# A streaming-encoder layer on eight cores: three streams per pair of blocks, and the sample tokens at the start

## What was changed

The block that held the sample becomes block 0 and goes first. `bg` is cut into three streams, each with its own place in the merge: `front` (norm, projections, keys, queries; 19 steps), `lru` (convolution, gates, scan; 14 steps) and `mix` (output, mix, norms; 12 steps). While pair p attends, `mix` ends pair p-1 (or the sample), `lru` runs pair p and `front` pair p+1; before, front and recurrence of pair p+1 stood in one line. `HOLDS` lists when a stream's steps hold one of the two PSUM banks that the streams share, and `order` keeps the others off it meanwhile. The sample attention runs ahead of pair 0, beside the fronts of the sample, of the block PRE and of pair 0; its cached quarters go round three places in V and KT rather than four, and one of the 16 casts of FFN weights is issued after each quarter's last use. FFN tile 0 is that of the sample (one block, whole tile beside pair 1), tiles 1 to 8 are of two pairs; tile 8 (pairs 14 and 15) runs alone at the end. `xl_s` and `krc` now lie in the hidden layer's memory.

```diff
+SAMPLE, PRE = -2, -1
+NA = 19
+NLRU = 14
+NMIX = 12
+def blocks_of(q):
+    return [0] if q == SAMPLE else [1] if q == PRE else [2 * q + 2, 2 * q + 3]
+def quarter_place(n):
+    return 8 + 8 * (n % 3)
+HOLDS = {
+    "a": {1: (0, 2), 3: (1, 4), 5: (1, 7, 0, 8), 8: (1, 10), 9: (0, 10), 11: (0, 12, 1, 12), 13: (0, 14, 1, 14), 15: (0, 16, 1, 16), 17: (0, 18, 1, 18)},
+    "b": {3: (0, 4, 1, 5), 6: (0, 7, 1, 8)},
+    "m": {1: (0, 2), 3: (0, 7, 1, 7), 10: (0, 11)},
+}
 def order(*streams):
...
+            take = HOLDS.get(name[0], {}).get(step, ())
+            if any(held[b] and held[b][0] != n for b in take[0::2]):
+                continue
...
-def run_program(start, fg, fg_sample, bg, ff):
+def run_program(start, fg, fg_sample, front, lru, mix, ff):
     start()
-    for tok, i in order(("a", 0, NBG, 0.0, 0.7), ("b", 0, NBG, 0.35, 1.0)):
-        bg(i, PRE if tok == "a" else 0, None)
+    for tok, i in order(("as", 0, NA, 0.0, 0.24), ("ap", 0, NA, 0.215, 0.42), ("f", 0, len(SAMPLE_STEPS), 0.25, 1.0),
+                        ("bs", 0, NLRU, 0.27, 0.5), ("bp", 0, NLRU, 0.5, 0.72), ("a0", 0, NA, 0.44, 0.94)):
...
     for p in range(NOWN):
-        streams = [("f", 0, 4 * p + 6, 0.0, 1.0), ("b", 0, NBG, 0.0, 1.0)]
-        if p >= 2:
+        streams = [("f", 0, 4 * p + 6, 0.0, 1.0), ("m", 0, NMIX, 0.0, 0.33), ("b", 0, NLRU, 0.04, 0.8)]
+        if p + 1 < NOWN:
+            streams.append(("a", 0, NA, 0.08, 1.0))
+        if p == 1:
+            streams.append(("w", 0, NUP + NDN, 0.0, 1.0))
+        elif p > 1:
             streams.append(("w", 0, NUP, 0.36, 1.0) if p % 2 == 0 else ("w", NUP, NDN, 0.0, 1.0))
...
-    for tok, i in order(("f", 0, len(SAMPLE_STEPS), 0.0, 1.0), ("b", 0, 12, 0.0, 0.2), ("w", 0, NUP + NDN, 0.2, 1.0)):
...
-    for i in range(12):
-        bg(i, None, SAMPLE)
+    for i in range(NMIX):
+        mix(i, NOWN)
     for i in range(NUP + NDN):
         ff(i, 8)
 def tile_blocks(k):
-    return 2 if k < 8 else 1
+    return 2 if k else 1
...
     def fg_sample(tok, st, i):
-        if st < 3 and tok in ("u", "d") and i >= 9 and (i - 9) % 8 == 0:
-            cache_load(st + 1, (i - 9) // 8)
+        if tok in ("u", "d") and i >= 9 and (i - 9) % 8 == 0:
+            n = 4 * st + (i - 9) // 8
+            pool.wait_ge(s["s_PV"], SBASE[st] + 8 * ((i - 9) // 8) + 8)
+            if n + 3 < 16:
+                cache_load(n + 3)
+            pool.dma_start(out=t.wff_bf[2 * n:2 * n + 2], in_=t.w_ffn[2 * n:2 * n + 2]).then_inc(s["d_wscr"], 16)
```

More of the change, by code:

```diff
@@ L46, in sample_steps @@
             out.append(("u", st, i))
[L47 to L52, removed]
+            n = 4 * st + i // 8 + 1
+            if i % 8 == 3 and n < 16:
+                out.append(("k", n // 4, n % 4))
         out += [("d", st, NB + 1), ("d", st, NB + 2), ("n", st, 0), ("t", st, 0)]
@@ L57 @@
 SAMPLE_STEPS = sample_steps()
-SUSE = {("u", u): u for u in range(UBASE[16])}
-SFREE = [("s_P", u + 1) for u in range(UBASE[16])]
+SUSE = {}
+SFREE = []
 for _t, _st, _i in SAMPLE_STEPS:
     if _t == "u":
-        SUSE[("u", UBASE[16 + _st] + _i)] = len(SFREE)
-        SFREE.append(("s_P", UBASE[16 + _st] + _i + 1))
+        SUSE["u", SBASE[_st] + _i] = len(SFREE)
+        SFREE.append(("s_P", SBASE[_st] + _i + 1))
     elif _t == "k":
-        SUSE[("k", _st, _i)] = len(SFREE)
+        SUSE["k", _st, _i] = len(SFREE)
         SFREE.append(("s_ktc", 4 * _st + _i + 1))
@@ L70 @@
     elif _t == "t":
-        SUSE[("t", _st)] = len(SFREE)
-        SFREE.append(("s_olat", NOWN + _st + 1))
-def order(*streams):
[L77 to L85, removed]
-def run_program(start, fg, fg_sample, bg, ff):
-    start()
-    for tok, i in order(("a", 0, NBG, 0.0, 0.7), ("b", 0, NBG, 0.35, 1.0)):
-        bg(i, PRE if tok == "a" else 0, None)
-    for p in range(NOWN):
-        streams = [("f", 0, 4 * p + 6, 0.0, 1.0), ("b", 0, NBG, 0.0, 1.0)]
-        if p >= 2:
+        SUSE["t", _st] = len(SFREE)
@@ new lines @@
+        SFREE.append(("s_olat", _st + 1))
+for _u in range(UBASE[0], UBASE[NOWN]):
+    SUSE["u", _u] = len(SFREE)
+    SFREE.append(("s_P", _u + 1))
+HOLDS = {
[3 rows of a table added]
+}
+def order(*streams):
+    left = [list(range(first, first + count)) for _, first, count, _, _ in streams]
+    held = {0: None, 1: None}
+    out = []
+    while any(left):
+        best = None
+        for n, (name, first, count, lo, hi) in enumerate(streams):
+            if not left[n]:
+                continue
+            step = left[n][0]
+            take = HOLDS.get(name[0], {}).get(step, ())
+            if any(held[b] and held[b][0] != n for b in take[0::2]):
+                continue
+            at = lo + (hi - lo) * (step - first + 0.5) / count
+            if best is None or at < best[0]:
+                best = (at, n, name, step, take)
+        _, n, name, step, take = best
+        left[n].pop(0)
+        out.append((name, step))
+        for b in held:
+            if held[b] == (n, step):
+                held[b] = None
+        for b, release in zip(take[0::2], take[1::2]):
+            held[b] = (n, release)
+    return out
@@ L99, in run_program @@
                 fg(i, p)
+            elif tok == "m":
+                mix(i, p)
+            elif tok == "a":
+                front(i, p + 1)
             elif tok == "b":
-                bg(i, p + 1, p - 1 if p else None)
+                lru(i, p)
             else:
-                ff(i, p // 2 - 1)
-    for tok, i in order(("f", 0, len(SAMPLE_STEPS), 0.0, 1.0), ("b", 0, 12, 0.0, 0.2), ("w", 0, NUP + NDN, 0.2, 1.0)):
[L105 to L110, removed]
-    for i in range(12):
-        bg(i, None, SAMPLE)
+                ff(i, p // 2)
+    for i in range(NMIX):
+        mix(i, NOWN)
     for i in range(NUP + NDN):
@@ L520, in mix_tr, with front @@
         ins.then_inc(s["s_x2t"], 1)
[L522 to L532, removed]
+    def front(k, q):
+        i = q + 2
+        j = q + 1 if q >= 0 else 0
         bl = blocks_of(q)
@@ L535, in bg, with lru, mix @@
         two, own = len(bl) == 2, q != PRE
-        if k == 8:
+        if k == 1:
             norm_tr(0, bl[0])
-        elif k == 9 and two:
+        elif k == 3 and two:
             norm_tr(1, bl[1])
-        elif k == 11:
[L541 to L548, removed]
+        elif k == 5:
+            kv_mm(bl[0], 0)
+            if own:
+                q_mm(j)
+        elif k == 8 and two:
+            kv_mm(bl[1], 128)
+        elif k == 9 and own:
+            q_tr(j)
+        elif k == 11:
+            if own:
+                q_lat(j, 0)
             kv_tr(q, i)
+        elif k == 13:
             if own:
-                q_lat(q, 0)
-        elif k == 19:
+                q_lat(j, 1)
             lin(i, 0, n)
+        elif k == 15:
             if own:
[L555 to L558, removed]
+                q_rope(j)
             lin(i, 1, n)
[L560 to L564, removed]
+        elif k == 17 and own:
+            q_rope_tr(j)
+            own_gate(j)
+    def lru(k, q):
+        i = q + 2
+        n = 128 * len(blocks_of(q))
+        if k == 3:
             gate(i, 0, n)
-        elif k == 26:
+        elif k == 4:
             gate(i, 1, n)
-        elif k == 28:
+        elif k == 6:
             gate(i, 2, n)
+        elif k == 7:
             gate(i, 3, n)
+    def mix(k, j):
+        if k == 1 and j:
+            out_tr(j)
+        elif k == 3:
+            mix_mm(j)
+        elif k == 10:
+            mix_tr(j)
     def fg(i, p):
         nu = 4 * p + 4
-        par = p % 2
+        par = (p + 1) % 2
         if i < nu:
@@ L633, in fg_sample @@
         if tok in ("u", "d") and i >= 2:
-            u = UBASE[16 + st] + i - 2
-            if i == 2:
-                pe.wait_ge(s["s_on"], NOWN + max(0, st - 1))
+            v = i - 2
+            u = SBASE[st] + v
+            kb = quarter_place(4 * st + v // 8) + v % 8 if v < NB else NB
+            if i == 2 and st > 1:
+                pe.wait_ge(s["s_on"], st - 1)
             pe.wait_ge(s["s_P"], u + 1)
@@ L639, in fg_sample @@
                 ins = pe.matmul(bank[O0 + st % 2][:, j * 129:j * 129 + 129], t.PT[u % 3][:, j * 128:(j + 1) * 128],
-                                t.V[:, i - 2, 0:129], start=i == 2 and j == 0, stop=i == NB + 2 and j == 1)
+                                t.V[:, kb, 0:129], start=v == 0 and j == 0, stop=v == NB and j == 1)
             ins.then_inc(s["s_PV"], 1)
@@ L685, in ff @@
                 ins.then_inc(s["s_wd"], 1)
-    run_program(start, fg, fg_sample, bg, ff)
+    run_program(start, fg, fg_sample, front, lru, mix, ff)
 def scalar_program(act, t, s):
@@ L818, in mix_sq @@
     def mix_sq(m):
[L819 removed]
+        act.wait_ge(s["s_olt"], m + 4)
         for dh in range(2):
@@ L832, in x1_stat @@
         rstd(stat[:, 12:13], D, stat[:, 13:14]).then_inc(s["s_x1stat"], 1)
[L834 to L874, removed]
-                decay(i, n)
-            elif k == 32:
-                root(i, n)
-        if m is not None:
```

(220 more changed lines are left out.)

192 lines of the change are left out of this document (80 added, 112 removed).

## The program it belongs to

```python
xn = rms_norm(x, g_pre_mix)
x_lru, gate, c_q, c_kv, k_r = split(xn @ w_in, [512, 1024, 1280, 1408])
xc, conv_new = causal_conv(x_lru, conv0, conv_w, conv_b)          # 4 taps
h, h_last = rglru(xc, h0, ...)                                    # gated linear recurrence over time
y_lru = h * gelu(gate)
q = rms_norm(c_q, g_q) @ w_uq;  ckv = rms_norm(c_kv, g_kv);  kr = apply_rope(k_r)
q_lat = q_nope @ w_uk                                             # 8 heads, latent of 128
o_lat = softmax(scale * (q_lat @ ckv.T + q_rope @ kr.T) + mask) @ ckv
mix = concat([y_lru, o_lat @ w_uv]) @ w_out
x = x + rms_norm(mix, g_post_mix)
hid = relu(rms_norm(x, g_pre_mlp) @ w_up)                         # 1024 -> 4096
x = x + rms_norm((hid ** 2) @ w_down, g_post_mlp)
```

## The kernel as it stood

| what | us |
|---|---|
| median of 3 runs | 1952.74 (1949.43 to 2040.96) |
| profiled execution, its own time | 1952.57 |
| span of the profiled core (slowest of 8) | 1950.7 (cores from 1890.5) |
| TensorE matmul busy | 1364.9 (70%) |
| ScalarE busy | 973.7 (50%) |
| VectorE busy | 604.0 (31%) |
| GpSimd busy | 200.9 (10%) |

### Its profile

One profiled execution on the slowest core, in us unless ns is written; L12 is line 12 of the kernel. 1 busy time (PEld: TensorE's weight loads), 2 busy tenths in 40 slices (PEclk: granted clock), 3 DMA queues, 4 the chain that ended last, 5 costly groups with the idle time before them and its releaser, 6 DMA issues.

```text
span 1950.7 us, 35539 instructions; the slowest of 8 cores (1890.5 to 1950.7 us)
## 1 busy us (share of the span) xinstructions
PE 1364.9 (70%) x11792; PEld 1005.9 (52%) x11792; DVE 604.0 (31%) x1362; ACT 973.7 (50%) x2126; POOL 200.9 (10%) x235
## 2 busy tenths in 40 slices
PE   0441043478587858786896989698988998688755
PEld 0130023365465737564664667566655766477543
DVE  2341043333533443334335242524233232301200
ACT  0353053554546455564656565667575655544310
POOL 2000000020011002100200120012000210142010
PEclk9975577799899979998998999899998999899957
DMA  8179763144334424432342343233322346468545
GB/s 217 49 101 109 102 76 91 35 143 149 117 111 144 132 76 134 141 113 91 131 145 92 97 131 123 99 94 129 118 82 80 120 106 102 76 153 161 134 127 197
DMA packets 110750, 225.73 MB, mean 116 GB/s; under 512 B 56944, under 2 KB 61680, under 8 KB 110064
## 3 DMA queue, kind: packets, MB, share of 16 engines
q1 hardware_dynamic: 73904, 199.16, 32.7%
q0 software_dynamic: 36672, 24.30, 12.2%
HBM read 235.99 MB, written 28.52 MB: 136 GB/s over the span
## 4 chain that ended last, share of the span: by engine, by line
PE 51%; ACT 16%; DVE 12%; issue 9%; DMA 7%; another core or an unknown queue 3%; DVEq 0%; ACTq 0%; SPq 0%; POOL 0%; POOLq 0%
PE bank L664 11%; PE bank L682 9%; PE bank L586 4%; PE bank L587 4%; PE bank L602 4%; PE bank L511 3%; PE bank L445 3%; DVE t_i L1057 2%; DMA wr<-wff_bf 2%; ACT PT L892 2%; DMA wff_bf<-w_ffn 2%; DMA stg_in<-w_in 2%; PE bank L509 2%; ACT t_i L782 1%
## 5 line engine op out<-in xcount | busy, mean ns | idle before, releaser
L892 ACT ACTIVATE PT<-bank 128x512 bf16<-128x512 f32 (+1 forms) x640 | 346.7, 554 | 395.4 <-PE bank L587 275.3
L664 PE MATMUL bank<-xn2T,wr 128*128 128x256 bf16 (+1 forms) x2304 | 281.9, 281 | 50.0 <-ACT rl L921 47.0
L682 PE MATMUL bank<-wr,hid 128*128 128x256 bf16 x2176 | 289.6, 279 | 33.5 <-DMA wr<-wff_bf 17.7
L664 PEld LDWEIGHTS bank<-xn2T,wr 128*128 128x128 bf16 x2304 | 223.3, 104 | 86.3 <-issue 61.4
L602 PEld LDWEIGHTS bank<-V,PT 128*128 128x128 bf16 x2176 | 175.1, 102 | 163.1 <-issue 50.9
L602 PE MATMUL bank<-V,PT 128*128 128x129 bf16 x2176 | 221.4, 227 | 33.4 <-ACT PT L892 24.0
L682 PEld LDWEIGHTS bank<-wr,hid 128*128 128x128 bf16 x2176 | 206.4, 100 | 70.4 <-issue 42.8
L1324 POOL TENSOR_TENSOR hid<-rl 128x512 bf16<-128x512 f32 (+1 forms) x144 | 149.3, 1037 | 838.0 <-ACT rl L921 838.0
L586 PE MATMUL bank<-qlatT,KT 128*128 128x512 bf16 x544 | 217.6, 400 | 22.8 <-ACT PT L892 22.0
L587 PE MATMUL bank<-qrT,krT 128*128 128x512 bf16 x544 | 217.9, 401 | 0.0
L921 ACT ACTIVATE rl<-bank 128x512 f32<-128x512 f32 (+1 forms) x144 | 82.4, 572 | 206.4 <-PE bank L664 206.3
(11 more groups left out here) (181 smaller groups left out, 1929.2 us busy)
## 6 DMA issues: line engine op xcount, KB each, us to landing
wr<-wff_bf SPq DMA_DIRECT2D x288, 512.0 KB, 3.8
x_in<-xp_all SPq DMA_DIRECT2D x33, 512.0 KB, 4.5
wff_bf<-w_ffn POOLq DMA_DIRECT2D x16, 1024.0 KB, 33.6
x<-xp_all SPq DMA_DIRECT2D x16, 512.0 KB, 5.4
y_own<-ff_sb SPq DMA_DIRECT2D x16, 512.0 KB, 3.1
stg_in<-w_in SPq DMA_DIRECT2D x8, 720.0 KB, 10.1
V<-cckv POOLq DMA_DIRECT2D x16, 256.0 KB, 5.6
ckv_p<-kv_f SPq DMA_DIRECT2D x33, 64.0 KB, 3.2
```

The lines of the kernel that those rows point to most:

```text
L664: ins = pe.matmul(bank[F][:, f2 * n:(f2 + 1) * n], t.wr[c % 3][:, ch, f2 * 128:(f2 + 1) * 128], t.xn2T[:, ch, 0:n], start=ch == 0, stop=ch ...
L682: ins = pe.matmul(bank[F][:, tt * 256:(tt + 1) * 256], t.hid[:, fc, tt * 128:(tt + 1) * 128], t.wr[c % 3][:, fc % 8, :], start=fc == 0 and ...
L892: act.activation(t.PT[u % 3][:, 0:n], src, AF.Exp, scale=ATTN_SCALE).then_inc(s["s_P"], 1)
```

## On the chip

The edit cost 0.91% of the run time.

The change made the kernel slower by 0.9%: 1970.97 us median against 1953.53 us, a ratio of 1.0091 (95% interval 1.0069 to 1.0113).

A forecast was written before the change was run, and what follows sets the result against it. Bound three ways: a start with TensorE starved by DMA casts and a stall, TensorE through the pairs, then sample attention and end behind them. 1953 - 147 + 105 - 45 = 1866 us, 8 in 10 between 1805 and 1930.

The forecast's parts named there:

- What follows the last pair, 147 us less: Behind the last pair: sample attention's 164 us saved, end with a two-block tile 125 us rather than 108; about 147 us back.
- The start to the end of pair 1, 105 us more: Start: cached quarters queue with the casts, sample's one-block tile beside pair 1; pair 1 ends at 465 us rather than 360.
- Pairs 2 to 15, 45 us less: From 360 to 900 us: recurrence no longer in line behind its pair's front; a third of TensorE's 132 us idle back.
- The rival named in the prediction: Streams wait for each other's PSUM banks, 45 us become 60 lost; casts add 60: 2030 us; slower by over 2%: 0.09.
- its second half, a start stretched by 60 us more: At the start: the casts stretch it by 60 us more, part of the way to 2030 us.

## Looking back

### Why the prediction was wrong

The forecast was 1866 us (1953 - 147 + 105 - 45) and faster by over 2%; measured were 1971 us, slower by 0.9% (ratio 1.0091, interval 1.0069 to 1.0113), which lies within 2%, given a chance of 0.16.

- **What follows the last pair, 147 us less: right, its last 17 us in part by luck.** On the profiled cores it fell from 272.8 to 121.1 us, 152 us less; the two-block tile that now ends alone was put at 125 us for the whole end and it took 121. The 17 us more than the 108 before were worked out from an up step of 1.88 us at the low clock that doubles its columns. Only the first one grew so (3.58 us); the next took 1.92 us, as the granted clock was 1.00 through the up steps behind it and not 0.50 as before the change.
- **The start to the end of pair 1, 105 us more: the number right, the working not given.** It went from 359 to 468 us, 109 more (339 to 462 on the median of the cores, 122 more). The prediction named the cached latents in the casts' queue and the sample's tile beside pair 1 but gave no sum for them; 94 of the 109 us had come by the end of pair 0, 15 came in pair 1. The casts of FFN weights and the cached latents share the DMA engines (69% busy from 98 to 468 us) and did not stretch the start further.
- **Pairs 2 to 15, 45 us less: this step failed.** They took 63 us more (1319 to 1382 us), so this one term is off by 108 us and is the whole miss. It took a third of the 132 us that TensorE idles from 360 to 900 us as time that a freer order would fill. The wait that the cut was to end did shrink: TensorE's wait for the end of a pair's attention went from 92 to 33 us. But the step did not count what the new order does to ScalarE and to the first third of the pairs, where as much and more came back. Even with both faults below removed, these pairs took 1304 us against 1309 before (medians of the eight cores) and 1314 with the streams undone and the sample first: cutting the line in three was worth 5 to 10 us there, not 45.

The loss in the pairs, 72 us on the median of the cores (1309 to 1381), has two causes, each changed with the other held; taking both away gave 77 us:

1. **The recurrence stands among the first steps of a pair (44 to 53 us).** In every second pair the FFN's up steps wait for the end of the pair ahead, and until then TensorE has only attention and what the streams give it. With convolution and gates set in there (the recurrence from 0.04 to 0.8 of the pair), on VectorE, on ScalarE and in the two shared PSUM banks, the end of the pair ahead came later: the first up matmul at 37.0 us into the pair rather than 27.0. TensorE idled more and ran at a lower granted clock (0.71 rather than 0.81 in that part of pair 10). With the recurrence moved to 0.383 to 0.888 of the pair, the table loads kept at four a pair, the pairs took 1337 us, and 41 of the 44 us came back in the pairs with up steps. Which of the three, the two engines or the banks, holds the pair's end most was not tried apart. A late first up matmul is not the whole price either: with the recurrence at 0.10 to 0.56 of the pair, and two loads, it came at 38.2 us and the pairs took 1342 us, 15 less than with the recurrence as changed and two loads.
2. **Two more table loads on ScalarE a pair (24 to 33 us).** ScalarE loads a table when it goes from tanh to logarithm or back. The banks' bookkeeping in the merge let the front's statistics (logarithms) in between the second gate and the third (tanh), so ScalarE changed its table four times a pair rather than twice: 54 loads of 1283 ns in pairs 2 to 15 rather than 28. With the logarithms of keys and queries replaced by exponentials, everything else in place, the pairs took 1357 us. The kernel before with one extra one-column logarithm between its gates took 1984 us, 1.7% more.

With the recurrence later, which removes both, the kernel takes 1894 us, faster than before by 3.0% (ratio 0.9695, 0.9656 to 0.9734). With the three streams undone and the sample still first it takes 1922 us (ratio 0.9847, 0.981 to 0.9884). So the sample's new place, with the casts and tiles that moved with it, gave 30 us (1.5% of 1951) of the 42 that its two terms had come to, and the streams took it back.

The rival named in the prediction, streams that wait for each other's PSUM banks and lose 60 us, hit the size (63 us) and part of the mechanism: waits for banks that gates held, 51 us, are in the trace after and not before. It missed the table loads, and its second half, a start stretched by 60 us more, did not come.

The Trainium skill says this of ScalarE in "ScalarE: Activation LUTs", section "Table sets: the hidden batching unit": batch activation calls by set, not by function. The trace agrees: tanh and logarithm alternating cost a load at every change, 1283 ns each.

### What to carry to other kernels

When steps of several chains are merged into in-order queues, list for each engine the order that results: whether ScalarE's functions still come in runs that share a table, and what stands ahead of the step that releases the next big block of TensorE work. Idle time of TensorE is no budget that a freer order can be counted on to fill; look at what the idle stretch waits for, and keep optional work out of the stretch that has the least filler. Put a new merge's pieces back one at a time: a range of two numbers here turned 0.9% slower into 3.0% faster.

### What the runs showed of the hardware

A table load of 1283 ns cost the kernel most of its time or all of it, though ScalarE was busy only 58% of pairs 2 to 15 before (762 of 1319 us). Without 26 of the changed kernel's loads these pairs took 24 us less, 0.9 us a load. With 28 more, each two with an added logarithm of 0.20 us, they took 33 us and 37 us more, 1.1 to 1.3 us a load. In those two kernels the price shows in what stands behind the load in ScalarE's queue: TensorE's wait for the cast of the convolution right behind the added logarithm grew from 31.9 to 51.4 us and from 18.0 to 39.3 us. What a load costs that nothing waits behind, no run shows.

The Trainium skill, "ScalarE: Activation LUTs", section "What ACT_TABLE_LOAD costs", gives 1283 ns for the load and a drain of about 1380 ns more for a change of table. The load is 1283 ns in every row here; no time of the drain shows: in pair 10 the next activation began 0.02 us after the load's end (1238.05 + 1.28 to 1239.35), and the price in the kernel was at most about that of the load alone.
